# Idle products on TensorE behind the sums that end each sub-layer of a hybrid decoder step

### What is the reference?

```python
def rms_norm(x, g):
    xf = x.astype(jnp.float32)
    y = xf * lax.rsqrt(jnp.mean(xf * xf, axis=-1, keepdims=True) + RMS_EPS)
    return (y * g.astype(jnp.float32)).astype(x.dtype)

def swiglu_ffn(x, w_gate, w_up, w_down):
    return _dense(jax.nn.silu(_dense(x, w_gate)) * _dense(x, w_up), w_down)

for i in range(DEPTH):                       # DEPTH = 2
    h = rms_norm(x, norm_mix_pre[i])
    mix = conv_mixer(h, ...) if i == 0 else mlstm_mixer(h, ...)
    x = x + rms_norm(mix, norm_mix_post[i])
    f = swiglu_ffn(rms_norm(x, norm_ffn_pre[i]), ffn_w_gate[i], ffn_w_up[i], ffn_w_down[i])
    x = x + rms_norm(f, norm_ffn_post[i])
```

### What does the change do?

A new tile `ones_row` (128 x 320, all ones) is set once by GpSimd at the start. Behind the sum over features in front of `pw2` (the layer norm) and behind each of the four sums in front of the norms that end a sub-layer (before `up0a`, `qkv`, `up1a` and the output), TensorE now runs 13 more products of the matrix of ones with this row, each a float32 product of 320 columns, into a PSUM bank that nothing reads. They stand behind the signal that tells ScalarE or VectorE that the sum is there, and ahead of TensorE's wait for the first prepared pair.

```diff
+        ones_row = sb("ones_row", [P, T])
@@ GpSimd, at the start
+            g.memset(ones_row[:, :], 1.0).then_inc(consts_ready, 1)
@@ TensorE
+            def keep_clock(bank, n):
+
+                for _ in range(n):
+                    sum_over_features(PS[:, bank, 0:T], ones_row[:, :], start=True, stop=True)
+
             def stat_post(no, g):
 
                 pe.wait_ge(br_acc, (no + 1) * (C + 1))
                 sum_over_features(PS[:, BANKS * ((g - 1) % 2), 0:T], acc[:, :], start=True, stop=True).then_inc(stat_sum, 1)
+                keep_clock(BANKS * ((g - 1) % 2) + 1, 13)
...
-            pe.wait_ge(consts_ready, 5)
+            pe.wait_ge(consts_ready, 6)
...
             sum_over_features(PS[:, b, 0:T], accA[:, :], start=True, stop=True)
             sum_over_features(PS[:, b + 1, 0:T], accB[:, :], start=True, stop=True).then_inc(stat_sum, 1)
+            keep_clock(b + 2, 13)
             phase(p, prep_windows("pw2"))
```

### What does the profiler show before the change?

One profiled execution on the slowest core, in us unless ns is written; L12 is line 12 of the kernel. 1 busy time (PEld: TensorE's weight loads), 2 busy tenths in 40 slices (PEclk: granted clock), 3 DMA queues, 4 the chain that ended last, 5 costly groups with the idle time before them and its releaser, 6 DMA issues.

```text
span 3162.9 us, 50861 instructions
## 1 busy us (share of the span) xinstructions
PE 2938.4 (93%) x18482; PEld 2777.5 (88%) x18482; DVE 1638.8 (52%) x2025; ACT 1046.7 (33%) x1232; POOL 456.7 (14%) x728
## 2 busy tenths in 40 slices
PE   7998349799999999999799999998999999999997
PEld 4775249799999999999688888997999999999997
DVE  1999974744443344444755445356544433444445
ACT  2000133443333333333423323344433333333332
POOL 2888840300000000000400000003000000000001
PEclk9999679899999999999899999998999999999998
DMA  5332114344444444444334343443444444444442
GB/s 155 122 125 94 60 63 146 100 149 149 147 152 148 151 147 150 149 152 148 93 102 149 104 153 130 153 135 111 140 147 152 146 153 147 152 147 150 149 150 83
DMA packets 370463, 423.23 MB, mean 134 GB/s; under 512 B 27034, under 2 KB 298114, under 8 KB 370018
## 3 DMA queue, kind: packets, MB, share of 16 engines
q1 hardware_dynamic: 363680, 399.61, 39.5%
q0 software_dynamic: 5744, 22.21, 2.3%
q10 hardware_dynamic: 960, 0.38, 0.1%
HBM read 409.22 MB, written 14.31 MB: 134 GB/s over the span
## 4 chain that ended last, share of the span: by engine, by line
PE 80%; DVE 9%; POOL 6%; issue 2%; ACT 1%; DMA 1%; ACTq 0%; POOLq 0%; DVEq 0%; SPq 0%
PE PS L1301 25%; PE PS L1303 24%; PE PS L1302 24%; POOL y_pair L480 3%; POOL prod L477 3%; DVE branch L949 2%; DVE x L976 2%; DVE lo L854 2%; PE PS L1299 1%; DVE xl L998 1%; PE PS L1500 1%; PE PS L1517 1%; PE PS L1494 0%; DMA vrows<-in_mlstm_g_norm 0%; DMA x_rows<-in_x_sample 0%
## 5 line engine op out<-in xcount | busy, mean ns | idle before, releaser
L854 DVE TENSOR_TENSOR lo<-raw,hi 128x1024 fp32r<-128x1024 f32 x688 | 854.9, 1243 | 1152.8 <-ACT hi L589 1152.7
L1301 PE MATMUL PS<-xh,hi 128*128 128x320 f32 x4096 | 1282.0, 313 | 79.2 <-issue 41.3
L1302 PE MATMUL PS<-xl,hi 128*128 128x320 f32 x4096 | 1273.6, 311 | 0.0
L1303 PE MATMUL PS<-xh,lo 128*128 128x320 f32 x4096 | 1273.6, 311 | 0.0
L589 ACT ACTIVATE hi<-raw 128x1024 fp32r<-128x1024 f32 x688 | 724.4, 1057 | 1185.4 <-PE PS L1303 1185.0
L1301 PEld LDWEIGHTS PS<-xh,hi 128*128 128x128 f32 x4096 | 776.9, 190 | 98.1 <-issue 52.3
L1302 PEld LDWEIGHTS PS<-xl,hi 128*128 128x128 f32 x4096 | 776.8, 190 | 0.0
L1303 PEld LDWEIGHTS PS<-xh,lo 128*128 128x128 f32 x4096 | 776.1, 189 | 0.0
L1303 PE MATMUL PS<-hh,lo 128*128 128x320 f32 x1408 | 435.1, 309 | 0.0
L1301 PE MATMUL PS<-hh,hi 128*128 128x320 f32 x1408 | 435.1, 309 | 0.0
L1302 PE MATMUL PS<-hl,hi 128*128 128x320 f32 x1408 | 435.1, 309 | 0.0
(11 more groups left out here) (261 smaller groups left out, 1359.8 us busy)
## 6 DMA issues: line engine op xcount, KB each, us to landing
raw<-in_ffn_w_gate SPq DMA_DIRECT2D x352, 256.0 KB, 2.9
raw<-in_ffn_w_up SPq DMA_DIRECT2D x352, 256.0 KB, 3.1
raw<-in_ffn_w_down SPq DMA_DIRECT2D x352, 256.0 KB, 3.0
raw<-in_conv_w_pw SPq DMA_DIRECT2D x192, 256.0 KB, 2.9
raw<-in_mlstm_w_v SPq DMA_DIRECT2D x64, 256.0 KB, 3.0
raw<-in_mlstm_w_out SPq DMA_DIRECT2D x64, 256.0 KB, 2.9
raw<-in_mlstm_w_q SPq DMA_DIRECT2D x64, 128.0 KB, 2.3
raw<-in_mlstm_w_k SPq DMA_DIRECT2D x64, 128.0 KB, 2.3
```

The lines of the kernel that those rows point to most:

```text
L854: v.tensor_tensor(lo[:, slot, :, :], raw[:, slot, :, :], hi[:, slot, :, :].bitcast(F32), ALU.subtract).then_inc(lo_done, 1)
L1301: mm(out, hi[:, slot, kk, cols], rhs_hi[:, k, :], start=begin, stop=False, skip_group_check=True)
L1302: mm(out, hi[:, slot, kk, cols], rhs_lo[:, k, :], start=False, stop=False, skip_group_check=True)
L1303: ins = mm(out, lo[:, slot, kk, cols], rhs_hi[:, k, :], start=False, stop=end, skip_group_check=True)
```

### What were the times without the change?

| what | value |
| --- | --- |
| time, median of 3 runs | 3166.46 us (3166.4 to 3168.1) |
| span of the profiled execution | 3162.9 us |
| TensorE matmul busy | 2938.4 us (93%) |
| TensorE weight loads busy | 2777.5 us (88%) |
| VectorE busy | 1638.8 us (52%) |
| ScalarE busy | 1046.7 us (33%) |
| GpSimd busy | 456.7 us (14%) |
| mean granted TensorE clock | 0.969 of full speed |
| chain that ended last | TensorE 80%, VectorE 9%, GpSimd 6% |

### Faster or slower?

New time over old: 0.9986, so close to no change.

| | kernel before | changed kernel |
| --- | --- | --- |
| time, median of 20 executions each | 3166.56 us (3158.32 to 3169.79) | 3162.14 us (3157.74 to 3165.95) |
| ratio, 95% interval | | 0.9986 (0.9980 to 0.9993) |
| span of the profiled execution | 3162.9 us | 3163.8 us |
| its device time | not listed | 3165.35 us |
| mean granted clock | 0.969 | 0.977 |

The median fell by 4.4 us, 0.14%; the interval is 2.2 to 6.3 us. By the bound of 0.2% that is no change, on the fast side. A single profile of one kernel is not its median: the profiled execution of the changed kernel took 3165.35 us, 3.2 us above its median, so the two spans (0.9 us slower) say nothing of the change. The stages inside them do.

A forecast was written before the change was run, and what follows sets the result against it. Behind the norms VectorE, busy without a break, was taken to set the pace. Gains of 1.4 (pw2) + 0.7 + 0.7 (feed-forward boundaries) + 0.3 (output) = 3.1 us gave 3163.4 us, between 3160.0 and 3167.0 us.

The forecast's parts named there:

- the second unit starts when VectorE has written its xl: At up0a, qkv and up1a: VectorE is busy without a break, so a faster first unit only lengthens TensorE's wait.
- every slow first unit been on the path: Rival at four boundaries: four times 3 us gained, about 3154 us; chance given for a faster result 0.09.
- the slow first unit takes 6.7 us: First unit of 24 products at clock 0.50: about 6.7 us, 3.6 us estimated at full clock, some 3 us less.
- the products fit the gap: TensorE's idle 9.28 us before the first unit: 13 products take 7.3 us there, so the clock should stay up.
- The feared way to a slower time: At pw2: clock stays low during the 13 products, about 14 us, time about 3171 us; slower given 0.04.
- The gain at pw2: At pw2: lo waits 1.57 us for hi after the slow first units; about 1.4 us come back.
- The late fall of the clock: Late in the preparation, lo waits 1.38 us; the fall may shift, 0.7 us counted for each feed-forward boundary.
- The end: Turning of the output: may gain 0.3 us.

### Why the prediction of no change by the bound was right

The prediction was 3163.4 us, between 3160.0 and 3167.0, a gain of 3.1 us that stays under the bound of 0.2% (6.3 us). Measured were 3162.14 us, 4.4 us less than before (interval 2.2 to 6.3 us).

**The main cause: at the norms VectorE, not TensorE, sets the pace, so that a faster first unit is only a longer wait.** Behind a norm TensorE works through eight units of 24 products, each with a pair of chunks that VectorE prepares (xl is the last part of a pair to be written). The prediction said that the second unit starts when VectorE has written its xl. With the products the first unit ran at a clock of 1.00, and the second started 6.77 us behind it at `up0a`, against 6.74 us before; TensorE's wait between them grew from 0.27 to 3.01 us. The stage at `qkv` took 54.03 to 54.08 us in nine profiled executions, with the products or without. The test from the other side: with five more products put between the ready first pair and the first unit at three norms (2.93, 2.93 and 4.62 us), at least 8 us in all if they had been on the path, the kernel took 3160.06 us against 3165.74 for the kernel before, ratio 0.9987 (0.9978 to 0.9996), where the changed kernel has 0.9986. Had every slow first unit been on the path, the three norms alone would have given 8.7 us; with the products at those three alone the kernel took 3164.14 us against 3165.74, ratio 0.9993 (0.9984 to 1.0002).

**That the slow first unit takes 6.7 us and would lose some 3 us: right but for a small reading.** The 6.7 us are the distance from its start to that of the second unit, with a wait of 0.27 us in it. The unit itself ran 6.47 us at `up0a` before and 3.76 us after, 2.7 us less. The 3.6 us for full clock were the author's estimate; in the kernel before the fourth unit of `up0a`, at a clock of 1.00, ran 3.78 us (587.34 to 591.12 us). The idle time that the prediction read at `up0a` came at the other boundaries too: TensorE stood idle for 9.04 us ahead of the first unit of `pw2`, 9.28 us ahead of those of `qkv` and `up1a` and 10.61 us ahead of the first turn of the output, and the clock was at 0.50 at the end of each of these waits.

**That the products fit the gap: right.** 13 products were put at 7.3 us, from 16 records in 4.48 us, for which the clock was at 1.00. They took 7.16 us at `up1a`, where it was at 1.00, 8.53 us at `up0a`, where it had dipped before them (0.50 from 559.2 to 561 us), and 7.79 us at `pw2`, where it rose during them (0.50 at 427 us, 1.00 from 429 us on). In the changed kernel TensorE then still waited 0.97 to 2.30 us for the first pair, and never less than 0.60 us in the other kernels with products. The feared way to a slower time, a clock that stays low at `pw2` for all 13, was not seen in the five profiled executions with products there: it was at 1.00 from 430 us on in each, and the 13 took 7.71 to 7.98 us.

**The gain at pw2, put at 1.4 us: right in its mechanism, but it isn't always there to be won.** The prediction had `lo`, which VectorE computes from a rounded weight piece (hi), wait 1.57 us behind the slow first units. That wait is gone, and the stage took 129.6 to 130.2 us with the products. Without them it took 131.0 and 131.1 us in two executions, but 129.7 and 129.8 us in two others, where the clock rose 2.8 and 3.0 us after the first unit began instead of 5.7 and 6.0 us. So the products are worth 1.0 us in the profiled pair, and nothing where the rise is early. The step missed here is that one profile of the cold start was read as its cost.

**The late fall of the clock, put at half of 1.4 us for each feed-forward boundary: mis-sized, and the products right ahead of it don't decide it.** Where it came it cost 2.0 us: `up0a` took 52.17 us instead of 50.19, since lo waited 1.38 us for hi, and the xl behind it, for which TensorE's last unit waited, then took 1.66 us instead of 1.01. The prediction had counted the first of the two only. But the fall came with products in front of the stage (52.34 us at `up0a`, 52.13 us at `up1a`) and stayed away without them (50.11 to 50.14 us). At `up0a` it was seen only in the two executions in which `pw2` also took 131 us or more; whether the one brings the other is not shown. In the profiled pair `up0a` won 1.98 us and `up1a` 0.03.

**The end, put at 0.3 us: nothing.** The first 12 turns shrank from 2.82 to 1.53 us, and the 36 behind them waited for x as before. From the last reciprocal to ScalarE's last copy of the output it was 22.34 us before and 22.35 after. With the products at the end alone the kernel took 3165.73 us against 3164.49, ratio 1.0003 (0.9994 to 1.0012).

**What the sum left out: the first head of qkv.** The prediction has no term for it. It has no added products, and the same work took 32.9 to 37.0 us. It took 32.9 to 33.1 us in the three executions in which the clock was at 0.50 behind TensorE's wait of 4.7 us only, and 34.4 to 37.0 us in the five in which it was at 0.50 again behind the wait of 1.4 us (from 1590 to 1596 us in the changed kernel). In the profiled pair it lost 2.67 us and ate most of the 2.95 us that `pw2` and `up0a` had won. With these waits and those of the two feed-forward preparations filled with products as well, the head took 31.53 us, the clock was at 1.00 in it, and the kernel took 3157.42 us against 3164.53, ratio 0.9979 (0.9970 to 0.9988), with 3.0 us between its fastest and slowest execution instead of 8.2 us. With the waits of the two preparations alone filled the ratio was 0.9987 (0.9978 to 0.9996), the head took 36.89 us, and 5.3 us lay between fastest and slowest. So a large part of the spread comes from the falls of the clock, and much of it from those in the head; the two intervals overlap, so how much of the gain is the head's is not settled. The moment of a change wasn't fixed either: in the two profiles of the unchanged kernel the clock rose 2.8 us after the first unit of `pw2` began in one and 5.7 us after it in the other.

**What stays open.** The terms that the stages show directly come to 1.0 us at `pw2` and to zero at `qkv` and at the end; the median fell by 4.4 us (2.2 to 6.3). The remainder may be that late falls came less often, in the head and at the feed-forward boundaries, when the work ahead of them was shifted; how often they come wasn't measured. That the sum of 3.1 us landed near the measured 4.4 us is in part luck, since the term of the end was empty, those of the late fall came or stayed away, and the head was missing. Nor do the single parts say where the gain is: with the products at `pw2` alone the ratio was 0.9991 (0.9982 to 1.0000), with those at the three norms alone 0.9993 (0.9984 to 1.0002), and with those at the end alone 1.0003 (0.9994 to 1.0012), and these intervals overlap. The kernel before is also not one time but two: of its 99 executions 24 took 3158.3 to 3160.8 us and 75 took 3163.4 to 3169.8 us. In the 20 with which the changed kernel was compared only one was of the lower group, so that a part of the 4.4 us can be chance. The two profiled executions of the kernel before, one of each group, differ by 1.3 us at `pw2`, 2.1 at `up0a`, 1.3 in the first head, 2.0 at `up1a`. Of the 31 executions of the changed kernel and of the one with products at `pw2` alone, 11 lie between the two groups.

### What carries over to other kernels?

Keeping TensorE's clock up paid here where TensorE's end was awaited (1.0 us at `pw2` in the profiled pair) and not where it wasn't (`qkv` took 54.05 us before and 54.07 after): look at what released the second unit behind the gap, not at how slow the first one was. At `up0a` it was VectorE with no idle time of its own; the gain became a longer wait (3.01 us instead of 0.27), and the clock fell to 0.50 behind that wait instead. Where executions of one kernel spread by several microseconds, look at the single times for groups, compare stages of more than one profile before a term is read from one, and look for the waits in stages that the change doesn't touch. Here products in the waits of the two feed-forward preparations left the ratio where it was (0.9987 against 0.9986), and with ten more in the waits of the first head it was 0.9979 and the spread 3.0 us instead of 5.3.

### What did the runs show of the hardware that was not expected?

- A cold start of the same two units took 10.26 or 8.98 us in two executions of the same kernel, by the moment at which the clock rose (5.7 or 2.8 us after the first unit began).
- Waits of the same length ended differently: in one execution of the kernel before, TensorE waited 3.04 us ahead of the fourth unit of `up0a` (587.34 us) and the clock stayed at 1.00, and it waited 3.04 us again ahead of the sixth (598.49 us) and the clock was at 0.50 from 599.5 us on. In the changed kernel it fell to 0.50 behind a wait of 3.01 us ahead of the second unit.
- Idle products in one gap of `up0a` moved a fall and did not prevent it. With the products ahead of the first unit alone, the clock fell at the next wait (0.50 from 576 or 577 us on); with products in the waits ahead of the second, fourth and sixth pair too it stayed at 1.00 from 562 to 610 us.
- The same code has two groups of times, 3158.3 to 3160.8 us and 3163.4 to 3169.8 us, with nothing between in 99 executions.
